# Suffix sums of the log decays as one plain fp32 matmul instead of two rounded ones

**Profile.** The page is one execution under the profiler, slowest core; times in us unless marked ns, Lnnn a source line. Parts: engine busy times, 40 slices in busy tenths (PEclk is TensorE's granted clock), DMA queues, the critical chain, the costliest instruction groups (busy, mean ns, idle before and its releaser), DMA issues.

```text
span 435.6 us, 6102 instructions; the slowest of 8 cores (427.3 to 435.6 us)
## 1 busy us (share of the span) xinstructions
PE 404.4 (93%) x2131; PEld 336.3 (77%) x2131; DVE 288.3 (66%) x609; ACT 264.9 (61%) x524; POOL 7.1 (2%) x16
## 2 busy tenths in 40 slices
PE   1987998998899989999989999999999999999993
PEld 1765786787898978977968888888888889888882
DVE  2635954758999999987967677475555565654324
ACT  3566637888898888855646784646454644733213
POOL 0002400000000000000000000000000000000000
PEclk9999898999899999999999999999999999999999
DMA  6788572108656646204824386646465474676002
GB/s 197 209 256 273 177 211 105 48 5 287 194 194 192 191 149 242 78 21 134 275 77 144 104 278 213 199 153 197 161 196 189 149 273 161 213 251 198 14 0 96
DMA packets 22030, 73.04 MB, mean 168 GB/s; under 512 B 3216, under 2 KB 3440, under 8 KB 22000
## 3 DMA queue, kind: packets, MB, share of 16 engines
q1 hardware_dynamic: 22000, 72.66, 52.2%
HBM read 71.60 MB, written 1.05 MB: 167 GB/s over the span
## 4 chain that ended last, share of the span: by engine, by line
PE 64%; DVE 17%; DMA 8%; ACT 5%; issue 4%; SPq 1%; DVEq 0%; ACTq 0%
PE bank L1664 10%; PE bank L1663 9%; PE bank L1662 9%; PE bank L1719 5%; PE bank L1721 5%; PE bank L1720 5%; DMA raw<-w_in 4%; DVE wl L865 3%; DVE x_lo L904 2%; DMA raw_t<-own_tok 2%; DVE p_lo L890 2%; DMA prev_mask<-first_mask 2%; PE bank L1559 2%; PE bank L1561 2%; PE bank L1560 2%
## 5 line engine op out<-in xcount | busy, mean ns | idle before, releaser
L865 DVE SCALAR_TENSOR_TENSOR wl<-raw,gains,wh 128x512 fp32r<-128x512 f32 (+2 forms) x144 | 99.8, 751 | 36.3 <-ACT wh L503 36.2
L503 ACT ACTIVATE wh<-raw,gains 128x512 fp32r<-128x512 f32 (+2 forms) x144 | 92.9, 716 | 20.7 <-DMA raw<-w_in 13.7
L1664 PE MATMUL bank<-wl,ht_hi 128*128 128x512 f32 (+1 forms) x192 | 72.8, 379 | 0.0
L1662 PE MATMUL bank<-wh,ht_hi 128*128 128x512 f32 (+1 forms) x192 | 72.3, 376 | 0.0
L1663 PE MATMUL bank<-wh,ht_lo 128*128 128x512 f32 (+1 forms) x192 | 72.0, 375 | 0.0
L1328 PE MATMUL bank<-wh,x_hi 128*128 128x512 f32 (+1 forms) x72 | 31.7, 440 | 14.2 <-DVE wl L865 14.2
L1663 PEld LDWEIGHTS bank<-wh,ht_lo 128*128 128x128 f32 x192 | 36.1, 188 | 7.7
L1662 PEld LDWEIGHTS bank<-wh,ht_hi 128*128 128x128 f32 x192 | 36.0, 188 | 7.0
L1664 PEld LDWEIGHTS bank<-wl,ht_hi 128*128 128x128 f32 x192 | 36.0, 188 | 6.9
L863 DVE TENSOR_TENSOR wl<-raw,wh 128x1024 fp32r<-128x1024 f32 x22 | 26.6, 1224 | 21.7 <-ACT wh L501 21.5
L1299 PE MATMUL bank<-kz_hi,p_hi 128*128 128x272 f32 x120 | 36.4, 304 | 0.1
(11 more groups left out here) (220 smaller groups left out, 771.3 us busy)
## 6 DMA issues: line engine op xcount, KB each, us to landing
raw<-w_gu SPq DMA_DIRECT2D x44, 512.0 KB, 5.2
raw<-w_down SPq DMA_DIRECT2D x22, 512.0 KB, 4.5
raw<-w_in SPq DMA_DIRECT2D x19, 512.0 KB, 7.8
raw_f<-pre_feat SPq DMA_DIRECT2D x16, 512.0 KB, 3.9
raw_t<-pre_tok SPq DMA_DIRECT2D x16, 512.0 KB, 5.0
raw<-w_out SPq DMA_DIRECT2D x8, 512.0 KB, 4.1
raw<-w_kz SPq DMA_DIRECT2D x4, 272.0 KB, 4.0
raw_f<-own_feat SPq DMA_DIRECT2D x4, 256.0 KB, 7.1
```

The lines of the kernel that those rows point to most:

```text
L503: e = act.activation(hi[:, o:o + w], raw[n % RAW_SLOTS][:, o:o + w], ACT.Copy, scale=g)
L865: e = dve.scalar_tensor_tensor(out=lo[:, c], in0=raw[n % RAW_SLOTS][:, c], scalar=g, in1=hi[:, c].bitcast(F32), op0=ALU.mult, op1=ALU.subt ...
L1662: pe.matmul(bank[:, 0:w], hi, w_hi, start=k == 0, stop=False)
L1664: e = pe.matmul(bank[:, 0:w], hi, w_lo, start=False, stop=k == KT - 1)
```

**Old kernel.**

| | us |
|---|---|
| median of 3 runs | 434.35 (433.98 to 436.1) |
| profiled execution, its own time | 437.42 |
| its span on the slowest core, core 6 | 435.6 |
| spans of the 8 cores | 427.3 to 435.6 |
| PE busy on core 6 | 404.4 |
| DVE busy | 288.3 |
| ACT busy | 264.9 |

**Computes.**

```python
log_a = jax.nn.log_sigmoid((z_g @ w_gla_gate) + b_gla_gate) / GLA_GATE_TAU
G = jnp.cumsum(log_a.reshape(B, nc, CHUNK, GLA_HEADS, GLA_DK), axis=2)
G_tot = G[:, :, -1]
k_dec = kc * jnp.exp(G_tot[:, :, None] - G)      # exp of a suffix sum
dS = jnp.einsum('bnthk,bnthv->nbhkv', k_dec, vc)
a_chunk = jnp.exp(G_tot)
S = a_chunk * S + dS                              # over the chunks, in order
```

**Patch.** DVE no longer makes `la_hi` and `la_lo`, nor the rounded constants. `suffix` multiplies the unrounded constant by `la` itself, in one matmul of plain fp32 operands. It waits for `la_ok`, and in the prefix for `carry_ok`, where it waited for `la_lo_ok`. Two pairs of buffers, one constant buffer and three semaphores are gone.

```diff
@@ buffers
-    sums_r = sbuf("sums_r", [P, 3 * P], F32R)
-    later_chunk_r, later_r, later_old_r = (sums_r[:, i * P:(i + 1) * P] for i in range(3))
-    la_hi = [sbuf1(f"la_hi{i}", [P, KEYW], F32R) for i in range(2)]
-    la_lo = [sbuf1(f"la_lo{i}", [P, KEYW], F32R) for i in range(2)]
@@ vector: log_gate
-            dve.wait_ge(la_ok, n + 1)
             if n >= TILES:
+                dve.wait_ge(la_ok, n + 1)
...
-                dve.wait_ge(carry_ok, n - TILES + 1)
-            dve.tensor_copy(la_hi[i][:, :], la[i][:, :]).then_inc(la_hi_ok, 1)
-            dve.wait_ge(la_hi_ok, n + 1)
-            dve.tensor_tensor(la_lo[i][:, :], la[i][:, :], la_hi[i][:, :].bitcast(F32), ALU.subtract).then_inc(la_lo_ok, 1)
@@ vector: constants
-        dve.tensor_copy(later_chunk_r, later_chunk)
-        dve.tensor_copy(sums_r[:, P:3 * P], cst[:, 3 * P:5 * P]).then_inc(sums_r_ok, 1)
@@ tensor: suffix, own tiles
-                pe.wait_ge(sums_r_ok, 1)
...
-                pe.wait_ge(la_lo_ok, n + 1)
-                pe.matmul(SUF[:, 0:KEYW], later_chunk_r, la_hi[i][:, :], start=True, stop=False)
-                pe.matmul(SUF[:, 0:KEYW], later_chunk_r, la_lo[i][:, :], start=False, stop=True)
+                pe.wait_ge(la_ok, n + 1)
+                pe.matmul(SUF[:, 0:KEYW], later_chunk, la[i][:, :], start=True, stop=True)
@@ tensor: suffix, prefix tiles
-            pe.wait_ge(la_lo_ok, n + 1)
-            rows, sums = (OLD, later_old_r) if n == NT - 1 else (slice(0, P), later_r)
-            pe.matmul(SUF[:, 0:KEYW], sums[rows, :], la_hi[i][rows, :], start=True, stop=False)
-            pe.matmul(SUF[:, 0:KEYW], sums[rows, :], la_lo[i][rows, :], start=False, stop=True).then_inc(suf_mm, 1)
+            pe.wait_ge(la_ok, n + 1)
+            pe.wait_ge(carry_ok, n - TILES + 1)
+            rows, sums = (OLD, later_old) if n == NT - 1 else (slice(0, P), later)
+            pe.matmul(SUF[:, 0:KEYW], sums[rows, :], la[i][rows, :], start=True, stop=True).then_inc(suf_mm, 1)
```

More of the change, by code:

```diff
@@ L261, in program @@
     f_in, t_in = [sem(f"f_in{i}") for i in range(2)], [sem(f"t_in{i}") for i in range(3)]
-    init, sums_r_ok, gate_w_ok = sem("init"), sem("sums_r_ok"), sem("gate_w_ok")
+    init, gate_w_ok = sem("init"), sem("gate_w_ok")
     x_hi_ok, x_lo_ok, x_sq, t_hi_ok, t_lo_ok = (sem(n) for n in ("x_hi_ok", "x_lo_ok", "x_sq", "t_hi_ok", "t_lo_ok"))
@@ L268, in program @@
     gate_mm, abs_ok, exp_ok, ln_ok = sem("gate_mm"), sem("abs_ok"), sem("exp_ok"), sem("ln_ok")
-    la_ok, la_hi_ok, la_lo_ok = sem("la_ok"), sem("la_hi_ok"), sem("la_lo_ok")
+    la_ok = sem("la_ok")
     suf_mm, dec_ok, carry_ok, kd_ok, kd_hi_ok = (
```

**Predicted.** PE was taken as full, with DVE late by under a microsecond at some prefix steps. Constants 0.5, own tiles -0.46 and prefix 1.15 summed to 1.2 us gain, 434.35 to 433.2 us, range 431.0 to 436.0.

**After the run.** The kernel now needs 0.64% less time.

| | before | after |
|---|---|---|
| median of 22 runs each, us | 436.5 | 433.3 |
| ratio, undisturbed runs | | 0.9936 (95% interval 0.992 to 0.9951) |
| span of the profiled execution, us | 435.6 (core 6) | 430.5 (core 7) |

The account below looks back on a forecast made before the run.

Parts of the forecast that it names:

- What bounds the kernel: PE sets most of the end; in the prefix it is full except where DVE's z_t is late before five gates.
- Constants, 0.5 us: At 41 us DVE drops two casts, 0.64 us; most passes through a later load, gain 0.5 us.
- Own tiles, 0.46 paid: Tiles 0 and 1: PE is full and DVE hidden, so both longer suffixes are paid, 0.46 us lost.
- Tiles 2 and 3, nothing either way: Tiles 2 and 3: PE waits absorb the longer product and DVE would only wait for ACT, gain 0.
- The prefix, 1.15 us: From 113.92 us to the prefix end: recovered PE waits less the longer suffixes give 1.15 us gain.
- The price of the plain product: Each suffix: two records of 0.23 us, 0.46 in all, 0.23 more than now; bounds 0.11 and 0.40 more.
- The sum: Whole kernel: 0.5 - 0.46 + 1.15 = 1.2 us gain, from 434.35 to 433.2 us.
- The case with the largest chance: Whole kernel: a change within 0.5% of the time before, chance 0.69.
- The case of a cheaper product: Suffixes: each costs only 0.11 us more, gain 3.0 us, time 431.4 us; chance 0.17.
- ACT in DVE's place: Prefix: ACT holds z_t, no waits recovered, PE's extra work added, at most 437.3 us; chance 0.11.
- Half recovered: Prefix: only half of the 4.3 us of waiting recovered, 435.3 us; chance 0.15 together with a dearer product.
- That DVE would save only 0.67 us a step: Prefix steps: the statistic waits for the carry, so 0.67 us go; first gate 0.1 us later, no own chance.

Follow-up runs that it names:

- e1: Kernel before with only the product changed to one plain fp32 matmul, VectorE still making the rounded parts: 1.0029 of before, 1.3 us slower.
- e2: Changed kernel with two rounded matmuls of one rounded log decay per suffix, low part left out, rounded constants made: 0.9864 of before.
- f2: Changed kernel with the two casts of the constants put back on VectorE, read by nothing: 0.9954 of before.
- f1: The changed kernel itself, run beside three variants on one chip: 0.9945 of before.
- e4: Changed kernel with a single rounded matmul per suffix, low part left out, rounded constants made as before: 0.9859 of before.

**Why the prediction was right and wrong, point by point.**

*What bounds the kernel.* Right. PE full, with DVE late at five gates: e1 left the five waits, e2 removed four and left 0.3 us of the fifth.

*Constants, 0.5 us.* Right as to size and place: 0.5 us arrives at the softmax (f2 against f1), of 0.64 freed; 0.4 is left already at v_m. The load did not swallow it: where it is quickest it lands 18.5 us after nsnk starts in the kernels with the casts (before, f2) and 18.0 to 18.1 in those without (the changed kernel, f1).

*Own tiles, 0.46 paid.* Mechanism right, term too large: 0.4 measured (44.0 to 44.4), since the product costs 0.19 to 0.20.

*Tiles 2 and 3, nothing either way.* Right. The waits there are as before, on core 7 of the changed kernel:

```profile
104.34 0.28 PE L1401 MATMUL bank<-cst,z_s 128*96 128x128 f32 x1 [2.10 <-DVE u L927]
...
108.75 0.47 PE L1444 MATMUL bank<-x_hi,kd_hi 128*128 128x512 f32 x1 [0.81 <-DVE stat L999]
```

*The prefix, 1.15 us.* The step that was mis-sized. It was 2.3 us. The mechanism was the one described, and three terms make up the difference. The price of a product was taken as 0.23 and is 0.19 (from the start of a gate to that of the second matmul of the outer product it is 0.60 us before and 0.79 after): 13 times 0.04 is 0.5 us. The lost time at a gate was counted up to the gate's start only; the slow first matmul behind the wait, 0.22 instead of 0.12 us to the next, goes as well at four of the five gates: 0.4 us, and this was not in the sum at all. At the end 0.35 us of waiting went, where 0.2 was booked. Together 1.15 + 0.5 + 0.4 + 0.15 = 2.2 of 2.3. That z_t holds the first gate a little was forecast rightly, at 0.07 us: its start keeps 0.11 us of the lost time, and the slow start behind it stays too. The row for the slow start was in sight: the spacing behind a gate with a wait and behind one without stood in the same timeline.

*The price of the plain product.* Two records, each as long as a rounded one of 512 columns: right, 0.43 instead of 0.46. The row of the 144-column records, from which the low bound of 0.34 came, does mislead, as the Trainium skill's page FP8 and Floating Point Precision, section TensorE Precision Notes, would have it: true fp32 is four passes. The runs agree to a tenth: 0.43 us against an estimate of 0.48 from four matmuls of 0.12.

*The sum.* 0.5 - 0.4 + 2.3 = 2.4 us by the sections, 2.8 (2.1 to 3.5) by the ratio; forecast 1.2. The case with the largest chance was a change within 0.5%, and the measured 0.64% lies just outside it. The case of a cheaper product, which carried most of the 0.21 for faster, came out with the sign and near the size (3.0) but for another reason in half of it.

*Rivals.* ACT in DVE's place: refuted by e2, where the stretch falls by 4.4 us; e4, with a lighter PE, has waits again that may be ACT's. Half recovered: refuted by the same run. That DVE would save only 0.67 us a step: refuted by the changed kernel (core 7), where in a step without a wait for ACT the row statistic follows the carry by 0.34 us, against 1.11 in rows 7:

```profile
163.73 0.41 DVE L938 TENSOR_SCALAR u<-bank 1x256 f32<-1x256 f32 x1
164.07 0.13 DVE L892 TENSOR_SCALAR stat<-stat 128x1 f32<-128x1 f32 x1
```

That is 0.77 us a step, as forecast. DVE is 10.2 us less busy, a little under the 11 to 12 that were expected.

**What to carry to other kernels.**

Where two engines are within a few per cent of each other, book a change that moves work between them twice, and count a removed wait with its start-up cost behind it: the idle number, the modelled tail, and the slow first instruction after it. A short product in plain fp32 that costs PE 0.2 us more than two rounded ones pays where it frees 0.8 us of an engine that PE waits for, and only there: with five plain products of seventeen the prefix stretch is 80.7 us, with all of them 81.7. To measure 1 us in 430, compare stretches between fixed instructions on all cores, not whole times.

**What was not expected of the hardware.**

The two lengths of the prefix stretch. PE waits twice for about 2.1 us within 7 us, ahead of the transpose and ahead of the first outer product, and after that the granted clock falls on some cores of the same run and not on others. In the changed kernel, PE in windows around the first outer product (length, busy, granted clock, DMA share, GB/s), core 0, and then core 2:

```profile
104.50:106.60 2.10, 0.07 (x1) 1.00 1.02 402
106.70:110.20 3.50, 3.50 (x10) 0.56 0.62 224
```

```profile
107.00:110.50 3.50, 3.50 (x18) 1.00 0.61 200
110.50:114.20 3.70, 3.70 (x27) 1.00 0.22 40
```

At 0.56, mostly the lower of the two levels (1.2 of 2.4 GHz), core 0 starts 10 matmuls in 3.5 us where core 2 starts 18. That is the 1.6 us. On core 7 of the same run the fall comes one wait earlier:

```profile
104.40:107.90 3.50, 3.50 (x16) 0.60 0.89 293
107.90:108.70 0.80, 0.05 (x1) 0.63 0.97 353
```

There it costs 0.2 us at most, because PE waits for the statistics until 108.75 anyway. In other runs (e1 on cores 0, 1 and 3) the clock falls before the second wait and is still low behind it, which again gives the long form. What a core shows changed from run to run without the code: 7 of 8 cores short in one profile of the changed kernel, 4 of 8 in another. The waits before it differ between the kernels. With the doubled product both are 1.6 to 1.7 us, and the clock fell on none of its 8 cores; in e2 and e4 they are 2.3 to 2.4 us where the clock is still up, and it fell on 15 of 16. That is one profile of each, and no run varied the waits alone.

The long own part goes with the same fall earlier, on five of the six cores that show it. On core 6 of before, the core from which the forecast was worked out, PE waits 2.0 us for the first transpose at 68.3 us, and then

```profile
69.30:72.00 2.70, 2.70 (x8) 0.50 0.02 9
```

Its own part is 45.6 us where seven others have 44.0 to 44.2. A fall of the clock is as large as the effect under study, and a median over cores mixes the forms.
